# Four x tiles turned ahead of each of the first four weight chunks, with the splits of the first three moved up, in a decoder-layer kernel

## The chip, the cores and the metric

The kernel runs on one core of a Trainium2 chip. The metric is the device time of one execution in microseconds (us), lower is better. A core has five engines that run their own instruction streams side by side: TensorE (PE in the profile; matrix products and transposes into the PSUM banks), VectorE (DVE), ScalarE (ACT), GpSimd (POOL) and SyncE (SP, which here only issues transfers). They are tied together by semaphores alone: an instruction waits until a counter has reached a value.

## The reference, cut to what matters

One step of a decoder layer for 256 prompt tokens and 8 x 4 sample tokens, 288 tokens in all. A combined input projection of x gives q, k, v of a sliding-window attention and of a dilated one, and two gates; then come the attentions, the output projection, a layer norm, a gated feed-forward part and a second layer norm.

```python
h = jnp.einsum('bsd,de->bse', x, w)            # x: 288 x 2048, w: 2048 x 9984
qa, ka, va, qb, kb, vb, ga, gb = jnp.split(h, SPLIT_POINTS, axis=-1)
...
mix = (jax.nn.sigmoid(ga) * pa + jax.nn.sigmoid(gb) * pb) @ w_out
h = layer_norm(ALPHA * x + mix, ln1_g, ln1_b)
gate, up = jnp.split(h @ w_ffn_in, 2, axis=-1)
f = (jax.nn.silu(gate) * up) @ w_ffn_out
return layer_norm(ALPHA * h + f, ln2_g, ln2_b)
```

All of it is float32. The change touches only the first microseconds of the input projection.

## The kernel before

**Products.** The activations stand transposed, with the 2048 features as 16 tiles (k) of 128 rows and the 288 tokens as columns. A float32 product is made of three products of halves: x is split into `XH` (rounded) and `XL` (the rest), each weight chunk into `whi` and `wlo`; TensorE adds whi·XH, whi·XL and wlo·XH. A weight chunk is 128 x 1024 numbers, 512 KB, and covers two of the 16 tiles by 512 output columns: 4 blocks of columns x 2 tiles x 3 products, 24 products of 128x288, into banks 0 to 3. Eight chunks make a group of the projection.

**Supply of weights.** SyncE issues the load of chunk c into `raw[c % 4]`; from chunk 4 on it waits for the low split of chunk c - 4. ScalarE writes `whi` (line 615 in `split`, line 623 for the first three chunks), VectorE writes `wlo` from raw and whi (line 898, and line 908 for the first three), and counts `lo_done`, for which TensorE waits ahead of each chunk. In the steady state both engines work three chunks ahead (`AHEAD` = 3): in the pass over chunk k they split chunk k + 3. So chunk 3 is split first thing in the pass over chunk 0, behind everything in the loop over x tiles.

**The x tiles.** x lies with tokens as rows. It comes in four pieces of 512 features, SyncE issuing them alternately with the first four chunks. TensorE turns one tile of 128 features at a time (`x_turn`, line 1292: two transposes of prompt rows from `xs_p`, one of sample rows from `xs_s`) into bank 4 + k % 4; ScalarE copies the bank to `XH[k]` (line 619), VectorE writes bank minus XH to `XL[k]` (line 903). A turn of tile k from 4 on waits for XL of tile k - 4, whose bank it takes, and every fourth for its piece of x. Chunk k's products wait for XL of tiles 2k and 2k + 1.

**Order, which is written out by hand.** TensorE turns tiles 0 to 7, multiplies chunk 0, turns 8 to 11, multiplies chunk 1, turns 12 to 15, and then goes on with chunks 2, 3, 4 and so on without turns. ScalarE's and VectorE's loops over the 16 x tiles hold the split of chunk 0 behind tile 3, of chunk 1 behind tile 7, of chunk 2 behind tile 11.

Of the kernel before, what the change touches and what calls it, by code (L numbers as in the profile page):

```python
# [148 lines left out]
def build(nc, x_prompt, x_sample, cache_a, cache_b1, cache_b2, cache_b3, rel_bias, w_in, a_sink, w_oa,  # L149
# [9 lines left out]
    with ExitStack() as ctx:  # L159
# [179 lines left out]
        def known_below(value, limit):  # L339
            return isinstance(value, int) and value < limit  # L340
# [242 lines left out]
        def _(act):  # L583
# [33 lines left out]
            for k in range(KT):  # L617
                act.wait_ge(xt_ready, k + 1)
                nc.scalar.activation(XH[:, k, :], bank[4 + k % 4][:, 0:T], ACT.Copy).then_inc(xh_done, 1)
                if k < 12 and k % 4 == 3:  # L620
                    c = k // 4
                    act.wait_ge(raw_in[c], 16)
                    nc.scalar.activation(whi[c][:, :], raw[c][:, :], ACT.Copy).then_inc(hi_done, 1)
# [258 lines left out]
        def _(dve):  # L882
# [18 lines left out]
            for k in range(KT):  # L901
                dve.wait_ge(xh_done, k + 1)
                nc.vector.tensor_tensor(XL[:, k, :], bank[4 + k % 4][:, 0:T], XH[:, k, :].bitcast(F32),
                                        ALU.subtract).then_inc(xl_done, 1)
                if k < 12 and k % 4 == 3:
                    c = k // 4
                    dve.wait_ge(hi_done, c + 1)
                    nc.vector.tensor_tensor(wlo[c][:, :], raw[c][:, :], whi[c][:, :].bitcast(F32), ALU.subtract).then_inc(lo_done, 1)
# [49 lines left out]
            def logits(u):  # L958
                blocks, s = UNITS[u], u % 4
                if u >= 4:  # L960
                    dve.wait_ge(t_ready, UNITS[u - 4][-1][0] + 1)
                if u == 0:
                    dve.wait_ge(kv_out, 16 * 6)
                if u == 2:
                    dve.wait_ge(unit_done, 32)
                for j, (n, *_) in enumerate(blocks):
                    dve.wait_ge(s_ready, n + 1)
                    dve.wait_ge(bias_in[n % 4], 16 * (n // 4 + 1))
                    b = bank[n % 3]
                    nc.vector.tensor_tensor_reduce(SPS[s][:, j, 0:128], b[:, 0:128], BIAS[:, n % 4, 128:256], 1.0, LOW,  # L970
                                                   ALU.add, ALU.max, MX[:, s, 0, j:j + 1]).then_inc(m_ready, 1)
                    nc.vector.tensor_tensor_reduce(SPS[s][:, j, 128:384], b[:, 128:384], BIAS[:, n % 4, :], 1.0, LOW,
                                                   ALU.add, ALU.max, MX[:, s, 1, j:j + 1]).then_inc(s_read, 1)
                dve.wait_ge(m_ready, blocks[-1][0] + 1)
                dve.wait_ge(s_read, blocks[-1][0] + 1)
                if len(blocks) == 1:
                    h = blocks[0][2]
                    nc.vector.tensor_scalar(NM[:, s, :], MX[:, s, :, 0], SINKB[:, h:h + 1], -1.0, ALU.max, ALU.mult)\
                        .then_inc(nm_ready, 1)
                else:  # L980
                    nc.vector.tensor_reduce(NM[:, s, :], MX[:, s, :, :], AX, ALU.max, negate=True).then_inc(nm_ready, 1)
# [305 lines left out]
        def _(pe):  # L1287
            def mm(out, lhsT, rhs, start, stop, **kw):
                return nc.tensor.matmul(out, lhsT, rhs, start=start, stop=stop, **kw)  # L1289

            def turn(out, in_, n=P):
                return nc.tensor.transpose(out, in_, ident[0:n, 0:n])  # L1292

            def chunk_products(ph, i, k, k0, hi, lo, banks, first, last, free_wait=None, after=None, kk=2, m_n=4, ready=None):

                c = ph.chunk0 + ph.chunks * i + k
                s = k % RING
                pe.wait_ge(lo_done, c + 1)
                w = CK // kk
                for m in range(m_n):  # L1300
                    if first and free_wait:
                        free_wait(m)
                    for q in range(kk):
                        a = whi[s][:, q * w + m * P:q * w + m * P + P]
                        b = wlo[s][:, q * w + m * P:q * w + m * P + P]
                        out = bank[banks + m][:, 0:T]
                        st, sp_ = first and q == 0, last and q == kk - 1
                        mm(out, a, hi[:, k0 + q, :], st, False)
                        mm(out, a, lo[:, k0 + q, :], False, False)
                        ins = mm(out, b, hi[:, k0 + q, :], False, sp_)  # L1310
                    if last and m < m_n - 1:
                        ins.then_inc(ready or tile_ready, 1)
                    if last and after and m:
                        after(m - 1)
                ins.then_inc(chunk_used, 1)
                if last and after:
                    after(m_n - 1)

            def x_turn(k):

                if k % 4 == 0:
                    pe.wait_ge(x_in[k // 4], 32 if k else 48)
                if k >= 4:
                    pe.wait_ge(xl_done, k - 3)
                b = bank[4 + k % 4]
                turn(b[:, 0:P], xs_p[:, 0, k * P:k * P + P])
                turn(b[:, P:2 * P], xs_p[:, 1, k * P:k * P + P])
                turn(b[:, 2 * P:T], xs_s[:, k * P:k * P + P], NS).then_inc(xt_ready, 1)

            def free_wait(ph, i, s=0):  # L1330

                def wait(m):
                    n = ph.tile0 + ph.tiles * (ph.sets * i + s) + m
                    if ph.chunk0 < PH_GATE.chunk0:
                        if not known_below(n, 4):
                            pe.wait_ge(ft_ready, n - 3)
                    elif not known_below(n, FREE0 + 4):
                        pe.wait_ge(tile_free, n - FREE0 - 3)
                return wait

            def project(kind, ph, i):
                n0 = ph.tile0 + 4 * i

                def rows(m):

                    pe.wait_ge(ft_ready, n0 + m + 1)
                    if not known_below(n0, 4):
                        pe.wait_ge(tok_ready, n0 + m - 3)
                        if kind == "q":
                            pe.wait_ge(setup_dve, 2)  # L1350
                    b = bank[4 + m]
                    if kind in ("k", "v"):
                        turn(b[:, 0:P], FT[:, m, 0:P])
                        turn(b[:, P:2 * P], FT[:, m, P:2 * P])
                    turn(b[0:NS, 256:384], FT[:, m, SEQ:T]).then_inc(ft_turned, 1)

                for k in range(8):
                    if known_below(n0, 1):
                        for t in (range(8), range(8, 12), range(12, 16), (), (), (), (), ())[k]:
                            x_turn(t)  # L1360
                        pe.wait_ge(xl_done, 2 * k + 2)
                    chunk_products(ph, i, k, 2 * k, XH, XL, 0, k == 0, k == 7, free_wait(ph, i),
                                   rows if kind != "qa" else None)
                if known_below(n0, 1):
                    pe.wait_ge(const_in, 16 * 10)
                    pe.wait_ge(tok_ready, 1)
                    mm(bank[4][:, 400:402], ROWSEL[:, :], SINK2[:, :], True, True)
                    mm(bank[4][0:NH, 0:384], REL4[0:32, :], OHP[:, :], True, True).then_inc(setup_pe, 1)

            loop(pe, PH_QB, lambda i: project("q", PH_QB, i))  # L1370
            loop(pe, PH_KB, lambda i: project("k", PH_KB, i))
            loop(pe, PH_VB, lambda i: project("v", PH_VB, i))
            loop(pe, PH_QA, lambda i: project("qa", PH_QA, i))
            def keys_a(k):
# [294 lines left out]
```

## Time and profile before

| | us |
|---|---|
| median of 3 timed runs | 1821.79 |
| lowest, highest | 1819.96, 1823.74 |
| the profiled execution, span | 1823.3 |
| TensorE busy | 1747.2 |
| VectorE busy | 995.4 |
| ScalarE busy | 725.3 |
| first product of the projection starts at | 14.00 |
| products of chunk 1, of chunk 2 start at | 21.66, 27.08 |

The span is the time from the first instruction to the last in one profiled execution; no other time of that execution is given, so the span stands for it, 1.5 us above the median of the timed runs. Matrix products overlap: the next one starts before the last has ended, so their pitch, not their duration, gives the rate. A timeline row gives start, length and what the engine waited for in square brackets; rows of like instructions in succession are merged (x4). The time from start to landing of a transfer is counted from the start of its issue.

### The profile page before, as it was taken

How to read it: one execution, taken by the hardware profiler on the slowest of the kernel's cores; microseconds unless marked ns; L12 is line 12 of the kernel's file. 1: busy time of each engine (PE TensorE's matmuls, PEld its weight loads, DVE VectorE, ACT ScalarE, POOL GpSimd, SP SyncE). 2: the span in 40 equal slices, each digit the busy share in tenths (PEclk: the TensorE clock that was granted, in tenths of full speed). 3: DMA queues.
4: the chain of work that ended last, by engine and by line, in shares of the span. 5: the costliest groups of instructions: out<-in, count | busy, mean ns of one | idle time of the engine just before them, and what ended most of it. 6: DMA issues, size and time to landing. Idle time of an engine off the chain costs nothing.

```text
span 1823.3 us, 32494 instructions
## 1 busy us (share of the span) xinstructions
PE 1747.2 (96%) x12451; PEld 1660.6 (91%) x12451; DVE 995.4 (55%) x1389; ACT 725.3 (40%) x1054; POOL 156.4 (9%) x257
## 2 busy tenths in 40 slices
PE   8999999998999998999959999999999999999995
PEld 7999999766989896999959999999999999999995
DVE  4457667554377575666664444444444444444546
ACT  4343443353433232334344544443333333333333
POOL 1012222323010100000050000000000000000001
PEclk9999999897999998999979999999999999999997
DMA  6579999668688887677837878876775555556541
GB/s 217 155 267 315 324 321 342 164 180 256 223 301 298 306 290 233 220 228 252 254 128 237 256 246 265 250 230 213 259 224 165 167 161 161 165 167 200 163 155 52
DMA packets 204717, 410.75 MB, mean 225 GB/s; under 512 B 12220, under 2 KB 105686, under 8 KB 200416
## 3 DMA queue, kind: packets, MB, share of 16 engines
q1 hardware_dynamic: 178384, 254.41, 43.7%
q10 hardware_dynamic: 7488, 91.33, 15.0%
q0 software_dynamic: 18768, 63.94, 10.8%
q8 instruction: 54, 0.88, 0.2%
q14 instruction: 23, 0.19, 0.0%
HBM read 403.47 MB, written 94.92 MB: 273 GB/s over the span
## 4 chain that ended last, share of the span: by engine, by line
PE 77%; DVE 8%; DMA 7%; issue 4%; ACT 2%; POOL 1%; DVEq 0%; SPq 0%; ACTq 0%
PE bank L1289 74%; DMA VST<-in_cache_b_dram 3%; PE bank L1292 3%; DMA raw<-in_w_in_dram 3%; DVE wlo L898 1%; DVE PV L1091 1%; DVE PV L1094 1%; POOL U L572 1%; ACT L859 1%; DVE U L1205 1%; DVE U L1195 1%; DVE VST L1082 1%; ACT whi L615 0%; DMA xs_s<-in_x_sample_dram 0%; DVE VST L1085 0%
## 5 line engine op out<-in xcount | busy, mean ns | idle before, releaser
L898 DVE TENSOR_TENSOR wlo<-raw,whi 128x1024 fp32r<-128x1024 f32 x473 | 576.1, 1226 | 646.9 <-ACT whi L615 646.3
L615 ACT ACTIVATE whi<-raw 128x1024 fp32r<-128x1024 f32 x473 | 498.2, 1060 | 837.6 <-PE bank L1289 611.0
L1289 PE MATMUL bank<-X1H,whi 128*128 128x288 f32 x1408 | 420.1, 298 | 17.6 <-DVE X1L L1212 11.7
L1289 PE MATMUL bank<-X1L,whi 128*128 128x288 f32 x1408 | 417.4, 296 | 0.0
L1289 PE MATMUL bank<-X1H,wlo 128*128 128x288 f32 x1408 | 415.8, 295 | 0.0
L1289 PE MATMUL bank<-XH,whi 128*128 128x288 f32 x1248 | 375.1, 301 | 0.7 <-issue 0.5
L1289 PE MATMUL bank<-XL,whi 128*128 128x288 f32 x1248 | 369.9, 296 | 0.0
L1289 PE MATMUL bank<-XH,wlo 128*128 128x288 f32 x1248 | 368.6, 295 | 0.0
L1289 PEld LDWEIGHTS bank<-X1H,whi 128*128 128x128 f32 x1408 | 265.7, 189 | 21.5 <-issue 16.8
L1289 PEld LDWEIGHTS bank<-X1H,wlo 128*128 128x128 f32 x1408 | 267.0, 190 | 0.0
L1289 PEld LDWEIGHTS bank<-X1L,whi 128*128 128x128 f32 x1408 | 266.1, 189 | 0.0
L1289 PEld LDWEIGHTS bank<-XH,whi 128*128 128x128 f32 x1248 | 235.7, 189 | 10.5 <-issue 9.2
L1289 PEld LDWEIGHTS bank<-XH,wlo 128*128 128x128 f32 x1248 | 236.7, 190 | 0.0
L1289 PEld LDWEIGHTS bank<-XL,whi 128*128 128x128 f32 x1248 | 236.0, 189 | 0.0
L1289 PE MATMUL bank<-HH,whi 128*128 128x288 f32 x704 | 209.5, 298 | 4.4 <-DVE HL L1261 4.4
L1289 PE MATMUL bank<-HL,whi 128*128 128x288 f32 x704 | 208.5, 296 | 0.0
L1289 PE MATMUL bank<-HH,wlo 128*128 128x288 f32 x704 | 207.8, 295 | 0.0
L1289 PEld LDWEIGHTS bank<-HH,whi 128*128 128x128 f32 x704 | 132.7, 189 | 4.9 <-DVE HL L1261 4.8
L1289 PEld LDWEIGHTS bank<-HH,wlo 128*128 128x128 f32 x704 | 133.3, 189 | 0.0
L1289 PEld LDWEIGHTS bank<-HL,whi 128*128 128x128 f32 x704 | 132.8, 189 | 0.0
L566 POOL TENSOR_TENSOR U<-U,MU 128x1152 f32<-128x1152 f32 x4 | 10.5, 2640 | 1066.8 <-ACT MU L821 1066.8
L1289 PE MATMUL bank<-MH,whi 128*128 128x288 f32 x256 | 76.4, 298 | 0.0
(234 smaller groups left out, 1789.7 us busy)
## 6 DMA issues: line engine op xcount, KB each, us to landing
raw<-in_w_ffn_in_dram SPq DMA_DIRECT2D x176, 512.0 KB, 3.6
raw<-in_w_in_dram SPq DMA_DIRECT2D x156, 512.0 KB, 6.0
out_dram<-in_cache_b_dram ACTq DMA_DIRECT2D x28, 2336.0 KB, 10.9
raw<-in_w_ffn_out_dram SPq DMA_DIRECT2D x88, 512.0 KB, 4.1
KST<-in_cache_b_dram POOLq DMA_DIRECT2D x32, 512.0 KB, 5.1
QST<-tok_scratch POOLq DMA_DIRECT2D x32, 512.0 KB, 6.6
VST<-in_cache_b_dram POOLq DMA_DIRECT2D x16, 1024.0 KB, 12.9
raw<-in_w_out_dram SPq DMA_DIRECT2D x32, 512.0 KB, 5.3
```

The source lines that it names most:

```text
L566: nc.gpsimd.tensor_tensor(v, v, MU[:, :].unsqueeze(1).broadcast_to([P, 4, T]), ALU.subtract)\
L572: nc.gpsimd.tensor_scalar(U[:, k, :], U[:, k, :], LNP[:, 1, k:k + 1], None, ALU.add).then_inc(b_added, 1)
L615: nc.scalar.activation(whi[s][:, :], raw[s][:, :], ACT.Copy).then_inc(hi_done, 1)
L859: nc.scalar.activation(SG[:, j, :], src[:, 0:T], ACT.Sigmoid).then_inc(sg_done, 1)
L898: nc.vector.tensor_tensor(wlo[s][:, :], raw[s][:, :], whi[s][:, :].bitcast(F32), ALU.subtract).then_inc(lo_done, 1)
L1082: nc.vector.tensor_tensor(heads(VST[:, step]), heads(VST[:, step]), p(1 + step), ALU.mult).then_inc(vp_done, 1)
L1091: nc.vector.tensor_tensor(heads(PV[:, :, :]), v, p(0), ALU.mult).then_inc(vp_done, 1)
L1094: nc.vector.tensor_tensor(PV[:, :, :], PV[:, :, :], VST[:, 0], ALU.add).then_inc(pv_ready, 1)
L1195: nc.vector.tensor_tensor(v[n], v[n], MU[:, :].unsqueeze(1).broadcast_to([P, 4, T]), ALU.subtract)\
L1205: nc.vector.scalar_tensor_tensor(out=U[:, k, :], in0=U[:, k, :], scalar=LNP[:, 2 * which, k:k + 1], in1=RS[:, :], op0=ALU.mult, op1=ALU.mu ...
L1289: return nc.tensor.matmul(out, lhsT, rhs, start=start, stop=stop, **kw)
L1292: return nc.tensor.transpose(out, in_, ident[0:n, 0:n])
```

## The change

TensorE turns four x tiles ahead of each of the chunks 0, 1, 2 and 3, where it turned eight, four, four and none. In the loops over the x tiles ScalarE and VectorE do the splits of chunks 0, 1 and 2 behind tiles 1, 5 and 9, where they stood behind 3, 7 and 11. Chunk 3's split stays behind tile 15. Nothing else differs: the same instructions, the same transfers, the same buffers.

```diff
             for k in range(KT):
                 act.wait_ge(xt_ready, k + 1)
                 nc.scalar.activation(XH[:, k, :], bank[4 + k % 4][:, 0:T], ACT.Copy).then_inc(xh_done, 1)
-                if k < 12 and k % 4 == 3:
+                if k in (1, 5, 9):
                     c = k // 4
                     act.wait_ge(raw_in[c], 16)
                     nc.scalar.activation(whi[c][:, :], raw[c][:, :], ACT.Copy).then_inc(hi_done, 1)
...
                 nc.vector.tensor_tensor(XL[:, k, :], bank[4 + k % 4][:, 0:T], XH[:, k, :].bitcast(F32),
                                         ALU.subtract).then_inc(xl_done, 1)
-                if k < 12 and k % 4 == 3:
+                if k in (1, 5, 9):
                     c = k // 4
                     dve.wait_ge(hi_done, c + 1)
                     nc.vector.tensor_tensor(wlo[c][:, :], raw[c][:, :], whi[c][:, :].bitcast(F32), ALU.subtract).then_inc(lo_done, 1)
...
                 for k in range(8):
                     if known_below(n0, 1):
-                        for t in (range(8), range(8, 12), range(12, 16), (), (), (), (), ())[k]:
+                        for t in (range(4 * k, 4 * k + 4) if k < 4 else ()):
                             x_turn(t)
                         pe.wait_ge(xl_done, 2 * k + 2)
```

On ScalarE, in the loop over the x tiles (XH from the banks 4 to 7; whi0, whi1, whi2 are the high halves of chunks 0 to 2), the difference of the two orders:

```order
 L619 ACTIVATE XH_61<-bank4 128x288
 L619 ACTIVATE XH_61<-bank5 128x288
+L623 ACTIVATE whi0_53<-raw0_49 128x1024
 L619 ACTIVATE XH_61<-bank6 128x288
 L619 ACTIVATE XH_61<-bank7 128x288
-L623 ACTIVATE whi0_53<-raw0_49 128x1024
 L619 ACTIVATE XH_61<-bank4 128x288
 L619 ACTIVATE XH_61<-bank5 128x288
+L623 ACTIVATE whi1_54<-raw1_50 128x1024
 L619 ACTIVATE XH_61<-bank6 128x288
 L619 ACTIVATE XH_61<-bank7 128x288
-L623 ACTIVATE whi1_54<-raw1_50 128x1024
```

Each split stands two tiles earlier; chunk 2's moves in the same way, and so do the low halves on VectorE (wlo at line 908 among the XL at line 903).

On TensorE, from the start to the products of chunk 2, the order before (rows with waits, and the first product of each chunk; whi0, whi1 and whi2 are of chunks 0, 1 and 2):

```order
L1292 MATMUL bank7<-ident_137,xs_s_64 128x32
L1292 MATMUL bank4<-ident_137,xs_p_63 128x128 [waits xl_done,x_in1]
...
L1289 MATMUL bank0<-XH_61,whi0_53 128x288 [waits lo_done,xl_done]
...
L1292 MATMUL bank4<-ident_137,xs_p_63 128x128 [waits xl_done,x_in2]
...
L1289 MATMUL bank0<-XH_61,whi1_54 128x288 [waits lo_done,xl_done]
```

And now:

```order
L1292 MATMUL bank7<-ident_137,xs_s_64 128x32
L1289 MATMUL bank0<-XH_61,whi0_53 128x288 [waits lo_done,xl_done]
...
L1292 MATMUL bank4<-ident_137,xs_p_63 128x128 [waits xl_done,x_in1]
...
L1289 MATMUL bank0<-XH_61,whi1_54 128x288 [waits lo_done,xl_done]
```

The turns that wait for the second piece of x (x_in1) have moved from ahead of chunk 0's products to behind them. In the same way those of x_in2 are now behind chunk 1 and those of x_in3 behind chunk 2, ahead of chunk 3.

## Rows read from the trace of the kernel before

**Rows 1.** The page: span, busy time by engine, and the chain by engine.

```profile
span 1823.3 us, 32494 instructions
...
PE 1747.2 (96%) x12451; PEld 1660.6 (91%) x12451; DVE 995.4 (55%) x1389; ACT 725.3 (40%) x1054; POOL 156.4 (9%) x257
...
PE 77%; DVE 8%; DMA 7%; issue 4%; ACT 2%; POOL 1%; DVEq 0%; SPq 0%; ACTq 0%
```

**Rows 2.** Waits of TensorE over the span: who waited, for whom, us in total, times, longest.

```profile
PE bank L1292 <- DMA xs_s<-in_x_sample_dram: 7.1, 2, 6.5
...
PE bank L1289 <- DVE wlo L898: 0.5, 1, 0.5
```

**Rows 3.** Chain that ended last, its start: start, us, what.

```profile
3.15 7.37 DMA xs_s<-in_x_sample_dram
...
27.15 17.79 PE bank L1289 x132
```

**Rows 4.** Timeline of TensorE, 10 to 28 us: start, us, engine, line, operation.

```profile
10.56 0.69 PE L1292 MATMUL bank<-ident,xs_p 128*128 128x128 f32 x2 [0.58 <-DMA xs_s<-in_x_sample_dram]
...
14.00 0.61 PE L1289 MATMUL bank<-XH,whi 128*128 128x288 f32 x1
14.41 0.44 PE L1289 MATMUL bank<-XL,whi 128*128 128x288 f32 x1
...
19.54 0.38 PE L1292 MATMUL bank<-ident,xs_p 128*128 128x128 f32 x2
...
21.66 0.40 PE L1289 MATMUL bank<-XH,whi 128*128 128x288 f32 x1
...
24.96 0.38 PE L1292 MATMUL bank<-ident,xs_p 128*128 128x128 f32 x2
...
27.08 0.40 PE L1289 MATMUL bank<-XH,whi 128*128 128x288 f32 x1
```

**Rows 5.** Timeline of ScalarE, 8 to 30 us.

```profile
8.29 0.41 ACT L619 ACTIVATE XH<-bank 128x288 fp32r<-128x288 f32 x1 [0.45 <-PE bank L1292]
...
10.02 0.41 ACT L619 ACTIVATE XH<-bank 128x288 fp32r<-128x288 f32 x1 [0.45 <-PE bank L1292]
10.32 1.05 ACT L623 ACTIVATE whi<-raw 128x1024 fp32r<-128x1024 f32 x1
...
20.14 2.04 ACT L619 ACTIVATE XH<-bank 128x288 fp32r<-128x288 f32 x4 [4.67 <-PE bank L1292]
22.07 1.05 ACT L623 ACTIVATE whi<-raw 128x1024 fp32r<-128x1024 f32 x1
...
27.50 2.95 ACT L615 ACTIVATE whi<-raw 128x1024 fp32r<-128x1024 f32 x3
```

**Rows 6.** Timeline of VectorE, 11 to 25 us.

```profile
11.40 1.23 DVE L908 TENSOR_TENSOR wlo<-raw,whi 128x1024 fp32r<-128x1024 f32 x1 [0.49 <-ACT whi L623]
...
23.16 1.23 DVE L908 TENSOR_TENSOR wlo<-raw,whi 128x1024 fp32r<-128x1024 f32 x1 [0.49 <-ACT whi L623]
```

**Rows 7.** Landing of the first weight chunk, issued at 2.17 us (last number, us).

```profile
raw<-in_w_in_dram SPq DMA_DIRECT2D x1, 512.0 KB, 5.6
```

**Rows 8.** Stretches on TensorE: length, busy (instructions), granted clock, DMA share, GB/s.

```profile
14.00:18.90 4.90, 4.90 (x21) 1.00 1.05 360
948.00:950.00 2.00, 2.00 (x10) 0.50 1.08 377
952.00:954.00 2.00, 2.00 (x18) 1.00 0.46 145
```

**Rows 9.** Timeline of TensorE around a pause that ends at 947 us.

```profile
947.02 0.40 PE L1289 MATMUL bank<-X1H,whi 128*128 128x288 f32 x1 [2.61 <-POOL X1L L574]
...
947.55 0.44 PE L1289 MATMUL bank<-X1H,whi 128*128 128x288 f32 x1
...
950.91 0.30 PE L1289 MATMUL bank<-X1H,wlo 128*128 128x288 f32 x1
```

**Rows 10.** Chain in the gate stage: start, us, what.

```profile
537.39 15.66 DMA VST<-in_cache_b_dram
```

## The prediction, made before the changed kernel was run

> **What bounds the kernel now.** I read the page first: TensorE is busy for 1747.2 of 1823.3 us, and 77% of the chain that ended last lies on it [rows 1]. Nothing else comes near, so whatever delays TensorE's work at the start moves the end, unless something later absorbs it. The list of TensorE's waits comes next. The reader is to see in it how little the splits of the weights cost today: over the whole span TensorE waits 0.5 us for a `wlo`, once, while it waits 7.1 us for the arrival of x [rows 2]. The first piece of x explains 6.5 of these; no order of the engines changes that. The start of the chain then says that from the second piece of x, issued at 3.15 us and landed 7.37 us later, TensorE's own work is the chain without a break to 44.9 us (27.15 + 17.79) [rows 3]. So the time to forecast is the moment at which the products of chunk 4 can begin. Before, chunk 2 starts at 27.08; chunks 2 and 3 have no turns and no waits between them, at 3.2 us each (24 products by 0.133 us; the last one before it, 21.66 to 24.96, took 3.30 with its first gap), so chunk 4 starts at 33.5 [rows 4].
>
> The timelines of the three engines give the durations. A group of four turned tiles takes 14.00 - 10.56 = 3.44 us ahead of the first products and 21.66 - 19.54 = 2.12 us behind them; chunk 0 takes 19.54 - 14.00 = 5.54 us, its neighbour 3.30 [rows 4]. That is the clock. The granted clock reads 1.00 from 14.0 to 18.9, but the products there last 0.44 us each, just as they do at 948 us where the granted clock is 0.50, which is 1.2 GHz; at 1.00 (2.4 GHz) they last 0.30 [rows 4, 8, 9]. The column misses the slow start; the durations show it.
>
> **The start of chunk 0.** The change takes turns 4 to 7 from ahead of chunk 0 (3.44 us of TensorE) and puts the first split behind XH tile 1. Tile 1 is copied from 8.29; a split queued behind a copy follows it by 10.32 - 10.02 = 0.30, so at 8.59 [rows 5]. The data are there: issued at 2.17 and landed after 5.6, at 7.8 [rows 7]. The low half follows the start of the high half by 11.40 - 10.32 = 1.08 and lasts 1.23 [rows 5, 6]: ready at 10.90, products at 10.93 with a few hundredths for the release. Gain: 14.00 - 10.93 = **3.07 us**. If the split were not ready before 10.32 as it runs today, the products would start at 12.66 and the gain be 1.34; the landing row excludes it, and I take 3.07.
>
> **Chunk 0 itself.** No trace shows it from this start. Before, the clock rose 5 us into it (24 products in 5.54 us). After the pause at 944 us the slow products run from 947.55 to 950.91, 3.36 us [rows 9]: with so short a slow stretch, 14 slow products and 10 fast ones take 4.7 us, 0.8 less. Without a rise inside it, 24 x 0.24 = 5.8, and the turns and the chunk behind it would be slow too: 4.0 more (1.3 + 2.5, and the 0.2). I take no change, 0, since the work that leads up to it is of the same kind; ends -0.8 and +4.
>
> **Turns 4 to 7 return behind it.** Three groups now stand between chunk 0 and chunk 4 instead of two, at full clock: **+2.12 us** [rows 4].
>
> **The waits that this makes.** This is the part on which the sign rests. Before, the split of chunk 1 runs while chunk 0 multiplies, the split of chunk 2 while chunk 1 does. Now chunk 1 is split behind XH tile 5, and tile 5 is turned only when chunk 0 has been multiplied; ScalarE and VectorE work their rows in order, so both halves of the split lie bare behind the turns. Its price can be read whole off the split of chunk 2 of today, which stands behind four turns: the group starts at 19.54, its low half runs from 23.16 for 1.23, and ends 4.85 us after the group's start [rows 4, 6]. Step by step it is the same: copy 0.60 after the first turn (20.14 - 19.54), three more tiles 1.6, 0.30, 1.08, 1.23. Today chunk 1's products cover it (27.08 is far behind 24.39). In the new order nothing does:
> - chunk 3's split stands behind all four tiles of its group: 4.85 + 0.03 - 2.12 = **2.76 us** of wait;
> - chunks 1 and 2 are split behind the second tile of theirs, two tiles (2 x 0.53) sooner: 3.82 - 2.12 = **1.70 us** of wait each.
>
> Sum of the waits 6.16. VectorE has the copies of the tiles to do as well, but each is 0.46 or less and ends before the high half does. The raw data are no brake: what SyncE reloads waits for a split, and each reload now starts at most some 5 us later, on work that is itself 5 us later.
>
> **Behind the front.** The split of chunk 4 follows at once behind that of chunk 3 (three splits in a row today take 2.95 us [rows 5]) and is hidden by chunk 3's 3.2 us of products. From there the program is the same, shifted.
>
> **Sum without the clock:** -3.07 + 0 + 2.12 + 6.16 = +5.2 us.
>
> **The clock in the new pauses.** Each chunk is now followed by 2.12 us of turns and a pause. Before, 2.12 us of turns alone (19.54 to 21.66) cost no clock: the next chunk took 3.30 [rows 4]. A pause of 2.61 us did: the product at 947.02 still lasts 0.40, the one at 947.55 lasts 0.44, granted 0.50 from 948 to 950, full again at 950.91 [rows 8, 9]. So 14 products cost 0.107 more each: 1.5 us. The last gap of the new order holds a pause of 2.76, longer than that one, with turns ahead of it. I take one fall there, **+1.5 us**. The two gaps with 1.70 lie between the two rows (2.12 of turns without a fall, 2.61 of nothing with one); I take no fall, and keep a fall in both as the next rival.
>
> The Trainium skill, page "TensorE: Matmul & The Clock Gate", speaks against this change: it says that pauses between bursts of products bring back the half clock, and that its full clock doesn't engage for work in transpose mode. The trace agrees that the first eight turned tiles didn't raise the clock. By that page the turns count for nothing in each gap, which would give the first rival's time below instead of mine.
>
> **Total:** +5.2 + 1.5 = +6.7 us. On the profiled execution's 1823.3 us that is 1830.0. The median of the timed runs is 1821.79, 1.5 lower, and they spread from 1819.96 to 1823.74, so a shift is what I forecast: 1821.8 + 6.7 = **1828.5 us**.
>
> **The rivals.**
> 1. *The clock falls in every gap.* For it: the turns of the start left it low. Against it: the 2.12 us group didn't lower it. Up to a whole chunk slow, 24 x 0.107 = 2.6, and the group of turns behind it slow, 3.44 - 2.12 = 1.3, for chunks 1 and 2: between 2 x 1.5 and 2 x 3.9 on top: 1831.5 to 1836.3 us.
> 2. *It never falls.* The sum without the clock: 1827.0 us.
> 3. *The delay is absorbed, and the kernel isn't slower.* Later, in the gate stage, the chain doesn't run over products but over transfers: one stretch of it waits 15.66 us for a transfer of VST from 537.39 [rows 10]. If such a stretch were fed by transfers that go by their own clock, 5 to 7 us of delay ahead of them would vanish there: 1821.8 to 1823 us. It decides if at least half the delay is taken up. Against it: these transfers are issued behind waits on work of this same chain, so they move with it.
> 4. *The splits stay hidden.* If they were somehow ready with the turns, the change would be worth -3.07 + 2.12 = -0.95 us: 1820.8 us. Even so it isn't 0.2%. Against it stands the order of both queues.
>
> **How the numbers follow.** My forecast gets 0.42, rival 1 0.27, rival 2 0.14, rival 3 0.10, rival 4 0.04; 0.03 is for what I don't see. 0.2% is 3.6 us, about what a measurement of this kernel tells from no change. Slower by more than that (over 1825.4) are the forecast and rivals 1 and 2, and a little of the rest: 0.85. Within it lie rivals 3 and 4, and chunk 0's low end with no fall: 0.13. Faster: 0.02. The range goes from 1825.0 (rival 2 less the 0.8 of chunk 0 and some of the spread of the runs) to 1834.0 (rival 1 to its middle); outside are rivals 3 and 4 and the top of rival 1.
>
> **What the new profile would show.** First product near 10.9 us. TensorE waiting for `wlo` three times before 40 us, 1.7, 1.7 and 2.8 us. Chunk 4's products at some 38.7 us or later. Products of 0.44 us again after the last pause. I am wrong if TensorE has no such waits, if the first product comes after 12 us, or if a stage behind 300 us takes less of the chain than before.

## The result and the profile after

The changed kernel takes 1833.11 us in the median of 4 runs (1831.16 to 1836.96) against 1820.88 us (4 runs): 12.2 us slower, ratio 1.006 with a 95% interval of 1.0043 to 1.0076. With the runs of the experiments below, the kernel before has medians of 1821.6 to 1822.7 us in sets of 23 to 29 runs, and the changed kernel 1832.70 us in 11 more, so the loss is rather 10 to 12 us. A run's time is 2.1 us more than its span (1832.58 us for the profiled execution, whose span is below).

The page of the changed kernel: its span, and the chain by engine.

```profile
span 1830.5 us, 32494 instructions
...
PE 78%; DVE 8%; DMA 7%; ACT 3%; issue 3%; POOL 1%; DVEq 0%; ACTq 0%; SPq 0%; POOLq 0%
```

TensorE still carries the chain [rows 1]. The question is what was put in front of it. Its waits, by the same view as [rows 2]:

```profile
PE bank L1292 <- DMA xs_s<-in_x_sample_dram: 6.1, 1, 6.1
...
PE bank L1289 <- DVE wlo L908: 5.6, 3, 2.1
...
PE bank L1289 <- DVE wlo L898: 3.3, 2, 2.8
```

Before, TensorE waited 0.5 us for a `wlo`, once. Now the view gives 5.6 us at line 908 in three waits and 3.3 at line 898 in two, of which 2.8 in one. The timeline of TensorE shows where they stand: first products of chunks 0 to 4, and the first turn of each group (to be read beside [rows 4]).

```profile
11.74 0.58 PE L1289 MATMUL bank<-XH,whi 128*128 128x288 f32 x1 [2.13 <-DVE wlo L908]
...
16.80 0.38 PE L1292 MATMUL bank<-ident,xs_p 128*128 128x128 f32 x2
...
20.69 0.37 PE L1289 MATMUL bank<-XH,whi 128*128 128x288 f32 x1 [1.71 <-DVE wlo L908]
...
23.95 0.38 PE L1292 MATMUL bank<-ident,xs_p 128*128 128x128 f32 x2
...
27.84 0.37 PE L1289 MATMUL bank<-XH,whi 128*128 128x288 f32 x1 [1.71 <-DVE wlo L908]
...
29.39 0.44 PE L1289 MATMUL bank<-XH,wlo 128*128 128x288 f32 x1
...
32.51 0.52 PE L1292 MATMUL bank<-ident,xs_p 128*128 128x128 f32 x2
...
37.63 0.58 PE L1289 MATMUL bank<-XH,whi 128*128 128x288 f32 x1 [2.80 <-DVE wlo L898]
...
43.31 0.29 PE L1289 MATMUL bank<-XH,whi 128*128 128x288 f32 x1
```

Chunk 0 starts at 11.74 instead of 14.00. Each later chunk stands behind a group of turns and then a pause with `wlo` as its end: 16.80 to 20.69, 23.95 to 27.84, 32.51 to 37.63. Chunk 4 begins at 43.31; before it began at 33.58, after chunks 2 and 3 of 3.30 and 3.20 us:

```profile
33.58 0.30 PE L1289 MATMUL bank<-XH,whi 128*128 128x288 f32 x1
```

So the front alone is 9.7 us later. The stretches of products between the pauses, with the granted clock as the number behind the count:

```profile
20.80:23.80 3.00, 3.00 (x23) 1.00 0.61 175
29.60:32.40 2.80, 2.80 (x13) 0.50 0.42 155
37.80:42.80 5.00, 5.00 (x21) 0.50 0.79 234
44.00:48.00 4.00, 4.00 (x33) 1.00 0.52 157
```

Chunk 1 ran at the full clock; the second half of chunk 2 (from the product at 29.39, 0.44 us long) and nearly all of chunk 3 at 0.50, which is 1.2 GHz. Chunk 2 takes 4.67 us instead of 3.2 to 3.3, chunk 3 takes 5.68.

The two engines that split, in the first gap. ScalarE's high halves of chunks 0 and 1, then VectorE's low half of chunk 1 (beside [rows 5, 6]):

```profile
9.28 1.06 ACT L623 ACTIVATE whi<-raw 128x1024 fp32r<-128x1024 f32 x1 [0.94 <-DMA raw<-in_w_in_dram]
...
18.24 1.05 ACT L623 ACTIVATE whi<-raw 128x1024 fp32r<-128x1024 f32 x1
```

```profile
19.32 1.23 DVE L908 TENSOR_TENSOR wlo<-raw,whi 128x1024 fp32r<-128x1024 f32 x1 [0.49 <-ACT whi L623]
```

The high half of chunk 1 starts 1.44 us after the first turn of its group (16.80), the low half ends at 20.55, and TensorE goes on at 20.69. It is all in series. TensorE turns tiles until 18.97 and is idle from there on, 1.71 us. The high half of chunk 0 waited for its data, which landed at 9.26; in the trace of before they had landed at 7.8.

The sum of the front, term by term: start -2.26; chunk 0 in 5.06 instead of 5.54, -0.48; gaps 3.89 + 3.89 + 5.12 instead of 2.12 + 2.12, +8.66; chunk 1 -0.04; chunks 2 and 3, partly or wholly slow, +1.37 and +2.48. That is +9.7.

### The profile page after: what moved, and what is told of

It reads as the page before. It is cut to its first block, busy times and chain, and to the rows that moved or that the text cites. A ratio compares the mean times of both kernels' runs of the same rounds, so it can differ in the third digit from the quotient of the medians.

```text
span 1830.5 us, 32494 instructions
## 1 busy us (share of the span) xinstructions
PE 1741.8 (95%) x12451; PEld 1657.3 (91%) x12451; DVE 994.9 (54%) x1389; ACT 724.8 (40%) x1054; POOL 156.7 (9%) x257
## 4 chain that ended last, share of the span: by engine, by line
PE 78%; DVE 8%; DMA 7%; ACT 3%; issue 3%; POOL 1%; DVEq 0%; ACTq 0%; SPq 0%; POOLq 0%
PE bank L1289 75%; DMA raw<-in_w_in_dram 6%; PE bank L1292 2%; DVE wlo L898 1%; POOL U L572 1%; ACT L859 1%; ACT whi L615 1%; DVE U L1205 1%; DVE PV L1091 1%; DVE VST L1082 1%; DVE U L1195 1%; DVE PV L1094 0%; DMA KA<-in_cache_a_dram 0%; POOL X1L L574 0%; DVE VST L1085 0%
## 5 line engine op out<-in xcount | busy, mean ns | idle before, releaser
L566 POOL TENSOR_TENSOR U<-U,MU 128x1152 f32<-128x1152 f32 x4 | 10.5, 2641 | 1064.5 <-ACT MU L821 1064.5
```

Source lines behind the costliest of these rows:

```text
L566: nc.gpsimd.tensor_tensor(v, v, MU[:, :].unsqueeze(1).broadcast_to([P, 4, T]), ALU.subtract)\
```

## The experiments

Two theories stood against each other. The first: the loss is the bare splits (pauses of TensorE that wait for both halves of a split in series) and the clock that falls in these pauses. The second: turns between chunks cost by themselves, or the loss lies elsewhere. The column "chunk 4" is the start of its first product in the profiled execution: all that differs between these kernels lies ahead of it.

| kernel | chunk 4 at, us | to before | median, us (runs) | to before on the same chip | ratio, 95% interval |
|---|---|---|---|---|---|
| before | 33.58 | | 1822.67 (29), 1821.61 (28), 1822.13 (23) | | |
| changed | 43.31 | +9.7 | 1833.11 (4) | +12.2 | 1.0043 to 1.0076 |
| e1 early splits | 32.16 | -1.4 | 1821.88 (12) | -0.8 | 0.9986 to 1.0009 |
| e2 filled pauses | 38.96 | +5.4 | 1828.47 (12) | +5.8 | 1.0023 to 1.0047 |
| e3 splits only | 33.33 | -0.3 | 1822.24 (10) | -0.4 | 0.9988 to 1.0008 |
| e4 turns only | 49.42 | +15.8 | 1839.17 (4) | +16.5 | 1.0080 to 1.0112 |
| e5 changed again | 44.47 | +10.9 | 1832.70 (11) | +11.1 | 1.0028 to 1.0059 |
| e6 start filled | 31.60 | -2.0 | 1821.65 (12) | 0.0 | 0.9979 to 1.0010 |
| e7 start filled, early splits | 31.50 | -2.1 | 1822.60 (12) | +1.0 | 0.9992 to 1.0017 |
| e8 start filled, fewer | 29.82 | -3.8 | 1819.48 (12) | -2.7 | 0.9977 to 1.0004 |
| e9 as e8, early splits | 30.29 | -3.3 | 1819.60 (12) | -2.5 | 0.9969 to 1.0000 |

**e1, take the waits away and keep the turns.** The order of turns is that of the changed kernel; only the splits stand earlier, so that those of chunks 1, 2 and 3 are done while the chunk before is multiplied.

```diff
-                if k in (1, 5, 9):
-                    c = k // 4
+                if k in (1, 3, 7, 11):
+                    c = k // 4 + (k > 1)
...
-                if isinstance(c, int) and c >= CHUNKS:
+                if isinstance(c, int) and (c >= CHUNKS or c == 3):
```

(The same on ScalarE and VectorE; the second hunk leaves chunk 3 out of the loop over the chunks, since it is split in the loop over the tiles.)

> The new order of turns kept (four ahead of each of chunks 0 to 3), but the splits of chunks 0, 1, 2, 3 behind x tiles 1, 3, 7, 11, so that those of chunks 1 to 3 run while the chunk before is multiplied. Theory (the loss is the three bare splits and the clock that falls in their pauses): no wait for a wlo but the first; first product near 11.7 us, then 5.1 + 3 x (2.1 + 3.3) us, chunk 4 at 33.0 us against 33.5 before: 1820.4 us, within 0.1% of before. Rival (turns between chunks cost by themselves, in clock or in transfers): chunk 4 at 37 us or later, 1825 us or more.

TensorE's waits for `wlo` over the span, and its timeline:

```profile
PE bank L1289 <- DVE wlo L908: 1.1, 1, 1.1
PE bank L1289 <- DVE wlo L898: 0.5, 1, 0.5
```

```profile
10.87 0.58 PE L1289 MATMUL bank<-XH,whi 128*128 128x288 f32 x1 [1.08 <-DVE wlo L908]
...
15.91 0.38 PE L1292 MATMUL bank<-ident,xs_p 128*128 128x128 f32 x2
...
18.02 0.40 PE L1289 MATMUL bank<-XH,whi 128*128 128x288 f32 x1
...
32.16 0.30 PE L1289 MATMUL bank<-XH,whi 128*128 128x288 f32 x1
```

One wait of 1.1 us, ahead of chunk 0, is all that is left of them, and a group of turns lasts 2.11 us again (15.91 to 18.02) with no pause behind it. Chunk 4 starts at 32.16, 11.2 us sooner than in the changed kernel and 1.4 sooner than before. The median is within the noise of the kernel before (0.9986 to 1.0009). Turns between chunks therefore cost their own 2.1 us and nothing more, neither a wait nor a fall of the clock; what costs is where the splits stand to them.

**e2, keep the waits and take the idleness away.**

```diff
                             x_turn(t)
+                        if k in (1, 2, 3):
+                            pe.wait_ge(xl_done, 4 * k + 1)
+                            for _ in range((0, 11, 11, 19)[k]):
+                                mm(bank[4][:, 0:T], XH[:, 0, 0:P], XH[:, 0, :], True, True)
                         pe.wait_ge(xl_done, 2 * k + 2)
```

> The changed kernel, with extra products that nobody reads in its three pauses (11, 11 and 19 of 128x288 into bank 4, XH of tile 0 by itself), so that the pauses stay but TensorE works in them. Theory: the pauses as waits cost about 5.4 us over the kernel before (-2.3 start, -0.5 chunk 0, +2.1 turns, +6.1 waits), and the rest of the 12 us is clock: products stay at 0.30 us behind every pause, chunk 4 at 39.0 us, 1826.3 us. Rival (the clock falls of the front are luck that the kernel before has as often): as the changed kernel, 1833 us.

TensorE's timeline at the first and the third pause, and the granted clock from the first turn's end to behind the third pause:

```profile
18.49 1.72 PE L1289 MATMUL bank<-XH 128*128 128x288 f32 x11
20.27 0.37 PE L1289 MATMUL bank<-XH,whi 128*128 128x288 f32 x1
...
32.83 2.78 PE L1289 MATMUL bank<-XH 128*128 128x288 f32 x19
35.70 0.37 PE L1289 MATMUL bank<-XH,whi 128*128 128x288 f32 x1
...
38.96 0.30 PE L1289 MATMUL bank<-XH,whi 128*128 128x288 f32 x1
```

```profile
18.50:35.60 17.10, 16.98 (x114) 1.00 0.23 64
```

The extra products (XH by XH, x11 and x19) stand where the pauses were, the granted clock is 1.00 throughout, and chunk 4 starts at 38.96, against 39.0 expected. So the new order with its pauses, but without a fall of the clock, costs 5.4 us in the front and 5.8 in the median. The rest of the changed kernel's loss goes with the clock. Its size is best read in the traces, since the second profile of the changed kernel (e5, below) has the same start of chunk 0 (10.71 and 10.72) and the same chunk 0 (5.65 and 5.66 us): chunk 4 starts at 44.47 there and at 38.96 here, 5.5 us apart. The medians are 4.2 to 4.6 us apart (1832.7 and 1833.1 against 1828.5), but they say little on the size: the means of the 15 and the 12 runs differ by 3.1 us, with a 95% interval (an estimate, resampled from the run times) of about 0.6 to 5.4. The clock stays up behind the same pauses when there is work in them; how often it falls without is counted behind e5.

**e3, the half of the change that moves the splits.** The diff to the kernel before is its two lines `if k in (1, 5, 9):` alone.

> The kernel before, with only the splits of chunks 0 to 2 moved up behind tiles 1, 5, 9; turns as before. Theory: nothing, since TensorE waits for turns and not for splits there: first product at 14.0 us, 1820.9 us within 2. Rival (the early split delays copies of x tiles and with them the turns): first product 0.5 to 1 us later.

TensorE, the turn of tile 4 and the first product of the projection:

```profile
10.70 0.69 PE L1292 MATMUL bank<-ident,xs_p 128*128 128x128 f32 x2 [1.37 <-DMA xs_s<-in_x_sample_dram]
...
14.14 0.61 PE L1289 MATMUL bank<-XH,whi 128*128 128x288 f32 x1
```

14.14 instead of 14.00, and the turn of tile 4 came 0.14 later in this execution for its x. Nothing else moves: moving the splits alone is worth nothing, because there TensorE is held by turns and x, not by the split.

**e4, the other half.** The new order of turns, with the splits behind tiles 3, 7 and 11 as they were.

> The new order of turns with the splits left behind tiles 3, 7, 11, 15. Theory: each of the pauses of chunks 1 and 2 grows to that of chunk 3 (2.8 us, 1.0 more each) and the first product comes some 0.5 us later: 2.5 us and possibly one more fall of the clock over the changed kernel, 1835 to 1838 us. Rival (the split's place doesn't matter, the turns do): 1833 us.

TensorE's waits for `wlo`:

```profile
PE bank L1289 <- DVE wlo L908: 8.4, 3, 2.8
PE bank L1289 <- DVE wlo L898: 3.9, 3, 2.8
```

Four waits of 2.8 us (8.4 for the three of line 908, one of 2.8 at line 898) instead of 2.1, 1.7, 1.7 and 2.8: a pause is as long as the number of tiles ahead of the split makes it. The first product starts at 13.04, chunk 4 at 49.42. TensorE, the first products of chunks 1 to 3 (23.57, 33.33, 43.96), and in chunk 1 the first slow one:

```profile
23.57 0.37 PE L1289 MATMUL bank<-XH,whi 128*128 128x288 f32 x1 [2.80 <-DVE wlo L908]
...
24.97 0.43 PE L1289 MATMUL bank<-XL,whi 128*128 128x288 f32 x1
...
33.33 0.58 PE L1289 MATMUL bank<-XH,whi 128*128 128x288 f32 x1 [2.80 <-DVE wlo L908]
...
43.96 0.58 PE L1289 MATMUL bank<-XH,whi 128*128 128x288 f32 x1 [2.80 <-DVE wlo L898]
```

I had expected 2.5 us over the changed kernel and at most one fall more, and it is 6 us, in the medians and in the front (49.42 against 43.31). The pauses grew as expected, by 2.1 us. The start came 1.3 us later instead of 0.5, chunk 0 took 0.5 us more, and the clock 2.2 us more: it fell behind each of the three pauses, and chunks 1, 2 and 3 take 4.8, 5.6 and 5.5 us by their starts and those of the turns behind them.

**e5, the changed kernel once more.**

> The changed kernel unaltered, for more runs and a second profile. Theory: pauses of 3.9, 3.9 and 4.9 us behind chunks 0, 1 and 2 whatever the execution, first product at 10.8 to 11.8 us, at least one fall of the clock before chunk 4; 1831 to 1835 us, 4 to 5 us above the kernel with filled pauses (e2). Rival (the four runs of the result lay high by chance): below 1829 us.

Granted clock in the chunks 1, 2 and 3 and behind them:

```profile
20.40:26.00 5.60, 5.60 (x24) 0.50 0.31 94
30.30:33.00 2.70, 2.70 (x12) 0.50 0.65 191
40.00:43.00 3.00, 3.00 (x15) 0.50 0.68 189
44.50:48.00 3.50, 3.50 (x28) 1.00 0.91 333
```

The pauses are the same in this execution (1.71, 1.71 and 2.80 us), the clock isn't: it is at 0.50 in all of chunk 1 too. Chunk 1 takes 5.90 us here and took 3.26 in the first profile, chunk 2 4.60, chunk 3 4.78. So the pauses are a fixed price, and the clock behind them varies from one execution to the next: 4 us in the first profile, 5.5 in this one.

Counted over all eleven profiles, by the durations of the products behind each group of turns between chunks: where an idle pause of 1.71 or 2.80 us followed the turns, the clock fell in eight of nine cases (changed kernel, e4, e5). Where the pause was filled, it fell in none of three (e2), and where the turns stood alone, in none of 17 (before, e1, e3, e6 to e9). So it is the idleness that lowers the clock, and the turns without it don't. The fall doesn't always show at once: in chunk 2 of the changed kernel and in chunk 1 of e4 the first slow product comes 1.4 us after the pause has ended (27.84 and 29.25, 23.57 and 24.97).

**e6 and e7, the slow clock at the start.** Extra products of `ones` by `ones` (128x128, into bank 0; each leaves two rows in the trace) while TensorE would wait for x, on the kernel before (e6) and on e1 (e7).

```diff
+                        if k == 0:
+                            pe.wait_ge(chain, 1)
+                            for _ in range(12):
+                                mm(bank[0][:, 0:P], ones[:, :], ones[:, :], True, True)
...
                             x_turn(t)
+                            if t < 4:
+                                for _ in range(2 if t < 3 else 8):
+                                    mm(bank[0][:, 0:P], ones[:, :], ones[:, :], True, True)
```

> The kernel before, with extra products that nobody reads (128x128, ones by ones, into bank 0) ahead of the first turn (12), behind turns 0 to 2 (2 each) and behind turn 3 (8), while TensorE would wait for x. Theory (the slow clock at the start costs what the durations say): turns 4 to 7 in 2.1 instead of 3.4 us and chunk 0 in 3.3 instead of 5.5: first product of chunk 0 at 12.7, chunk 4 at 29.9 to 30.5 us, 3.5 us less, 1819.2 us. Rival (the clock falls back among the turns, or the extra products are in the way): chunk 4 at 33 us or later, no gain.

> The same extra products at the start of the kernel with the new order of turns and early splits (e1). Theory: first product of the projection at 10.9 us, since the landing of the first weight chunk sets it, chunk 0 in 3.3 instead of 5.0 us, chunk 4 at 30.4 us, 1.8 us less than e1 and 3.1 us less than before: 1819.5 us. Rival (the clock is low again when chunk 0 starts, since it begins behind turns and a wait): as e1, 1821.9 us.

TensorE in e6, around the turn of tile 4 and the first product of the projection:

```profile
10.26 2.05 PE L1289 MATMUL bank<-ones 128*128 128x128 f32 x16
12.14 0.38 PE L1292 MATMUL bank<-ident,xs_p 128*128 128x128 f32 x2
...
14.26 0.40 PE L1289 MATMUL bank<-XH,whi 128*128 128x288 f32 x1
```

The turns of tiles 4 to 7 take 2.12 us (12.14 to 14.26) instead of 3.44, and chunk 0 takes 3.31 (the next turn starts at 17.57), so the clock is up. But the extra products themselves ran to 12.1 us, while the second piece of x had landed at 10.5 in the trace of before: 1.6 us of the gain were given back. Chunk 4 starts 2.0 us sooner, the median shows none of it, and the interval (0.9979 to 1.0010) would hold a gain of 2 us as well as nothing. e7 missed in the same way: the last extra products held chunk 0 to 12.00 us, and it ended within the noise. Neither settles what 2 us at the front are worth.

**e8 and e9, with fewer of them.**

```diff
-                            for _ in range(12):
+                            for _ in range(11):
...
-                                for _ in range(2 if t < 3 else 8):
+                                for _ in range(1 if t < 3 else 4):
```

> As e6 with fewer extra products (11 ahead, 1 behind each of turns 0 to 2, 4 behind turn 3), since in e6 the turn of tile 4 began 1.6 us after its x had come in before (12.14 instead of 10.56). Theory: tile 4 turned from 10.6 us, chunk 0 from 12.7, chunk 4 at 30.0 us, 3.5 us less than before: 1818.5 us. Rival (what the start gains is lost again in later falls of the clock, as e6's equal median could say): 1821.5 us.

> The same fewer extra products in the new order of turns with early splits. Theory: chunk 0 from 10.9 us, chunk 4 at 30.4 us, 3.2 us less than before: 1818.8 us. Rival: 1822 us, as e1 and e7.

TensorE in e8 (first extra products, turn of tile 4, first products of chunks 0 and 4), then in e9 (last extra products, first products of chunks 0 and 4):

```profile
1.05 5.07 PE L1289 MATMUL bank<-ones 128*128 128x128 f32 x22 [1.05 <-DVE ones L900]
...
10.32 0.44 PE L1292 MATMUL bank<-ident,xs_p 128*128 128x128 f32 x2
...
12.49 0.40 PE L1289 MATMUL bank<-XH,whi 128*128 128x288 f32 x1
...
29.82 0.30 PE L1289 MATMUL bank<-XH,whi 128*128 128x288 f32 x1
```

```profile
9.54 1.16 PE L1289 MATMUL bank<-ones 128*128 128x128 f32 x8
10.79 0.37 PE L1289 MATMUL bank<-XH,whi 128*128 128x288 f32 x1
...
30.29 0.30 PE L1289 MATMUL bank<-XH,whi 128*128 128x288 f32 x1
```

Chunk 4 starts at 29.82 and 30.29 us, 3.8 and 3.3 before the old kernel, as worked out. The medians are 2.7 and 2.5 us lower than before and 13 to 14 lower than the changed kernel. Against the kernel before the intervals end at 1.0004 and 1.0000, so a gain is likely, not shown.

## Why the prediction was right, and where not

**What bounds it: right.** Chunk 4's start was the thing to forecast: over eleven profiled executions with starts from 29.8 to 49.4 us, the medians follow it within 3.1 us, and within 1.1 for all but e6, e7 and the first four runs of the changed kernel. Rival 3, that a later stage absorbs the delay, is out: 5.4 us at the front were 5.8 at the end (e2), 15.8 were 16.5 (e4). One sign that I had named for it is there all the same in the first profile: from the start of the run of 384 products in the chain to that of 96 it took 192.5 us before (270.72 to 463.19) and 188.9 in the changed kernel (281.38 to 470.23). But e9, whose front is earlier and not later, takes 189.7 us there, and e7, whose front is earlier too, 192.5. The granted clock from 350 to 480 us goes along: 0.87 before and 0.88 in e7, 0.92 in the changed kernel and 0.93 in e9. It is the clock of that stretch that varies, and no delay that vanishes.

**The start of chunk 0: right in kind, its data vary.** Forecast 10.93; 11.74 and 10.71 us in two profiles. The difference is the landing of the first weight chunk (9.26 in the first; in the second the high half starts at 8.25 without a wait for it), which I had taken from one execution as if it were fixed.

**Chunk 0: between my ends.** I took no change; it took 5.06 and 5.65 us against 5.54.

**The turns and the waits: right.** Gaps forecast as 3.82, 3.82 and 4.88 us were 3.89, 3.89 and 5.12 (the turns of the last ran partly slow; 4.98 in e5). The release from VectorE to TensorE took 0.14 us (20.55 to 20.69), not the few hundredths that I had put down without a row for them. Front without clock: forecast +5.2, measured +5.4 in e2. e1 shows the step by which they arise, e3 and e4 that each half of the change does what the order of the queues says.

**The clock in the pauses: the step that failed, by its size.** I put down one fall, with 14 slow products, +1.5 us. It cost 4 us in one profile and 5.5 in the other. Two things were wrong in that term. I held 2.12 us of turns plus 1.70 of pause for a gap in which the clock stays up, since 2.12 us of turns alone had not lowered it; it fell behind that gap in one of two cases for chunk 1 and in both for chunk 2. This is the larger part: five falls in the two profiles where I had one in each. And I took the length of a slow stretch from a single row pair, 947.55 to 950.91 [rows 9], 14 slow products. Three of the five stretches agree with it (13, 12 and 13 slow products); two were longer, 22 in chunk 3 of the first profile (37.63 to 43.04 us) and all 24 of chunk 1 in e5. Together that is 35 and 49 slow products instead of 14. The result is the time of my first rival (1831.5 to 1836.3 us, 0.27), not of the forecast: direction, range and the terms without the clock held, the likeliest case did not. That the median lies inside the range, 0.9 us below its upper end, is owed to that rival's share in it and not to my account of the clock. The Trainium skill, page "TensorE: Matmul & The Clock Gate", sections "Why this matters for your kernels" and "Part 4: PE-mode transpose", says that idle gaps between bursts of products bring the half clock back and that the full clock doesn't engage for work in transpose mode. It was the better guide than my row: the clock fell in five of the six gaps of the two profiles, and e2 agrees, 1.00 throughout with work in the pauses. No run here tells apart whether turns count as idleness, or only don't prevent a fall.

**The base.** I read the profiled span of before (1823.3) as that execution's time. Since a time is 2.1 us above its span, that execution took about 1825.4 us, in the upper part of what the kernel shows (1815.83 to 1828.98), and the shift to the median was right only because I forecast a difference.

## What to carry to other kernels

When work is moved behind a chunk, ask of every in-order queue what it now does after that work and before the next: two splits of 1.1 and 1.2 us that were hidden, become the path as soon as the row ahead of them waits for the engine they feed. Place the preparation of chunk k + 1 ahead of the rows that wait for chunk k's end. And price a pause of TensorE at more than its length: here 6 us of pauses brought a half clock behind them that cost 4 to 5.5 us more.

## What the runs showed of the hardware that was not expected

The clock's part isn't the same from run to run. Two profiles of one and the same program had pauses alike to 0.01 us and the granted clock at 0.50 in chunk 1 in one and at 1.00 in the other. The rest of the program has such places too: the profiled execution of before has a mean granted clock of 0.972, that of the changed kernel one of 0.976 although its front is slower, and between them the 9.7 us of the front are 7.2 us in the span (1830.5 against 1823.3). In the stretch from 270.72 to 463.19 us of before, 281.38 to 470.23 of the changed kernel, 3.6 us of the 9.7 are made up again, with a granted clock of 0.87 before and 0.92 now (350 to 480 us).

```profile
core 0: 1823.3 us, clock 0.972
```

```profile
core 0: 1830.5 us, clock 0.976
```

In sets of ten runs or more, single executions of one kernel lie 6 to 17 us apart (e9: 1813.64 to 1830.77). What shifts these falls was not tried. For a change of 2 us in this kernel, twelve runs are too few.
